# A decoder layer on eight cores: modulation rows inside the partial products, three PSUM banks for the sums, and a weight tile in quarters

### What is the reference?

```python
mod = silu(c) @ w_ada + b_ada
shift, scale, gate = split(mod, 3)
h = rms_norm(x, norm_g) * (1 + scale) + shift      # 2048 wide
z = h @ w_in                                       # 2048 x 5376
q, k, v, g_attn, u, v_s, g_sgu = split(z)
attn = window_attention(q, k, v, sinks) * silu(g_attn)
sgu = u * (tril(w_s) @ layer_norm(v_s) + b_s) * silu(g_sgu)
x = x + gate * (concat(attn, sgu) @ w_out)
out = rms_norm(x, final_g)
```

### What does the change do?

Eight things in the order of the diff: the row of sh2 moves from behind K0 to behind V0; the sums go through three banks (4, 5, 7) in turn, where they had two; u0 is loaded and waited for in quarters; ScalarE copies the scale row for part 1 between two first parts; bank 6 instead of bank 7 takes the columns of scale and shift; the eight products of bl and br come ahead of the last block's transposes; scale row j+1 is computed before group 6 of part j, and its columns before group 7; VectorE scales after its sixth group.

```diff
--- before.py
+++ after.py
@@ -30,7 +30,7 @@
 
 SHM, COM, GTM = 4, 5, 6
 
-SHIFT_AT = {12: 4, 14: 5, 16: 6}
+SHIFT_AT = {12: 4, 14: 5}
 GATE_AT = {23: 0, 28: 1, 30: 2, 33: 3}
 
 OUTS = [(b, h) for h in range(2) for b in range(3)] + [(b, h) for b in range(3, 8) for h in range(2)]
@@ -42,6 +42,11 @@
 
 PARTS = [(j, g) for j in range(3) for g in (0, 2, 1, 3, 4, 5, 6, 7)] + [(3, g) for g in (2, 3, 0, 4, 5, 1, 6, 7)]
 SUMS = [(j, g) for j, g in PARTS if g >= 2]
+
+
+def sum_bank(s):
+
+    return (4, 5, 7)[s % 3]
 
 
 def alike(i):
@@ -253,7 +258,7 @@
              ("g2", 0, ((pe_ada, 14),)), ("gs0", 1, ((pe_ada, 15),)), ("g3", 0, ((pe_ada, 16),)),
              ("gs1", 0, ((pe_ada, 17),)), ("w0", 3, ((pe_g, done(GS0 - 1)),)), ("w1", 2, ((pe_g, done(GS0 - 1)),)),
              ("w2", 1, ((pe_g, done(GS0 + 3)),)), ("w3", 0, ((pe_g, done(OUT0 - 1)),))]
-    QUARTERED = ("q0", "q1", "ga0")
+    QUARTERED = ("q0", "q1", "u0", "ga0")
     d_quarter = {name: [sem("d_%s_%d" % (name, j)) for j in range(4)] for name in QUARTERED}
     tile_at = {}
     uses = [0] * 7
@@ -406,7 +411,9 @@
                 load("sc%d" % j)
                 load_quarter("q0", j)
                 load_quarter("q1", j)
-            for name in ("u0", "u1", "sh0", "sh1", "kv", "sh2", "sh3"):
+            for j in range(4):
+                load_quarter("u0", j)
+            for name in ("u1", "sh0", "sh1", "kv", "sh2", "sh3"):
                 load(name)
             for j in range(4):
                 load_quarter("ga0", j)
@@ -509,7 +516,7 @@
             def first_part(g):
                 for h in range(2):
                     e.wait_ge(pe_sp, 2 * SUMS.index((0, g)) + h + 1)
-                    copy(acc[g - 2][:, sl(h, 512)], bank(4 + h), 0.125).then_inc(act_sp, 1)
+                    copy(acc[g - 2][:, sl(h, 512)], bank(sum_bank(2 * SUMS.index((0, g)) + h)), 0.125).then_inc(act_sp, 1)
 
             square(0)
             for b in range(9):
@@ -525,10 +532,14 @@
             scale(0)
             e.wait_ge(pe_su, 4)
             copy(R.rearrange("p a b -> p (a b)"), pair(2), 0.5).then_inc(act_su, 1)
-            for g in range(2, 8):
-                first_part(g)
             for j in range(1, 4):
+                if j == 1:
+                    for g in range(2, 6):
+                        first_part(g)
                 mod_row(j, SC0 + j + 1, bank(6))
+                if j == 1:
+                    first_part(6)
+                    first_part(7)
                 scale(j)
             e.wait_ge(pe_g, done(0))
             copy(qT[:, 0], pair(0), 0.125).then_inc(act_q, 1)
@@ -654,7 +665,7 @@
             def scale(j):
                 c0 = 16 + 4 * j
                 e.wait_ge(pe_mt, j + 1)
-                stt(modT[:, c0:c0 + 4], bank(7, c0, c0 + 4), 0.5, badaT[:, c0:c0 + 4], ALU.mult, ALU.add).then_inc(dve_mod, 1)
+                stt(modT[:, c0:c0 + 4], bank(6, c0, c0 + 4), 0.5, badaT[:, c0:c0 + 4], ALU.mult, ALU.add).then_inc(dve_mod, 1)
                 e.wait_ge(dve_mod, 2 * j + 1)
                 stt(geff[:, 4 * j:4 * j + 4], modT[:, c0:c0 + 4], 1.0, ngT[:, 4 * j:4 * j + 4],
                     ALU.add, ALU.mult).then_inc(dve_mod, 1)
@@ -670,14 +681,16 @@
                     e.wait_ge(pe_sp, 2 * SUMS.index((j, g)) + h + 1)
                     e.wait_ge(act_sp if j == 1 else dve_sp, 2 * alike(last) + h + 1)
                     a = acc[g - 2][:, sl(h, 512)]
-                    stt(qT[:, g, sl(h, 512)] if j == 3 else a, bank(4 + h), 0.125, a, ALU.mult,
+                    stt(qT[:, g, sl(h, 512)] if j == 3 else a, bank(sum_bank(2 * SUMS.index((j, g)) + h)), 0.125, a, ALU.mult,
                         ALU.add).then_inc(dve_sp, 1)
 
             scale(0)
+            scale(1)
             for j in range(1, 4):
-                scale(j)
                 for g in range(2, 8):
                     add_part(j, g)
+                    if j < 3 and g == 6:
+                        scale(j + 1)
                 if j == 3:
                     e.wait_ge(pe_g, done(1))
                     ts(qT[:, 1], pair(1), 0.125, None, ALU.mult, ALU.bypass).then_inc(dve_q, 1)
@@ -702,7 +715,7 @@
                     ts(V[:, 4:8].rearrange("p a b -> p (a b)"), bank(2 * pr(V1)), 0.5, None, ALU.mult,
                        ALU.bypass).then_inc(dve_v, 1)
             e.wait_ge(pe_mt, SHM + 1)
-            stt(modT[:, 0:16].rearrange("p (j m) -> p j m", j=4), bank(7, 0, 16).rearrange("p (m j) -> p j m", j=4), 0.5,
+            stt(modT[:, 0:16].rearrange("p (j m) -> p j m", j=4), bank(6, 0, 16).rearrange("p (m j) -> p j m", j=4), 0.5,
                 badaT[:, 0:16].rearrange("p (j m) -> p j m", j=4), ALU.mult, ALU.add).then_inc(dve_mod, 1)
             e.wait_ge(dve_mod, 9)
             cp(shc[:, :, 4], modT[:, 0:16]).then_inc(dve_mod, 1)
@@ -887,22 +900,20 @@
                            first and kc < 4, last and kc >= 12)
                 m.then_inc(pe_ada, 1)
 
-            def cols(m, col, n):
+            def cols(m, b, col, n):
 
                 e.wait_ge(act_mr, m + 1)
                 for c in range(4):
-                    i = mm(bank(7, col + n * c, col + n * c + n), modrow[:, m % 2, sl(c)], sel[:, 0:n], True, True)
+                    i = mm(bank(b, col + n * c, col + n * c + n), modrow[:, m % 2, sl(c)], sel[:, 0:n], True, True)
                 return i
 
             def scale_row(j):
                 if j >= 1:
-                    e.wait_ge(act_mr, j)
+                    e.wait_ge(dve_mod, 2 * j - 1)
                 row("sc%d" % j, cact, 6)
 
             def scale_cols(j):
-                if j >= 1:
-                    e.wait_ge(dve_mod, 2 * j - 1)
-                cols(j, 16 + 4 * j, 1).then_inc(pe_mt, 1)
+                cols(j, 6, 16 + 4 * j, 1).then_inc(pe_mt, 1)
 
             for b in range(9):
                 e.wait_ge(dve_xn, b + 1)
@@ -926,20 +937,22 @@
                 if b == 7:
                     e.wait_ge(dve_su, 5)
                     scale_row(0)
+                    e.wait_ge(dve_su, 7)
+                    for g in range(8):
+                        m = mm(pp[2][:, sl(g)], bl[0:2, sl(g)], br[0:2, sl(g)], True, True)
+                    m.then_inc(pe_su, 1)
             scale_cols(0)
-            e.wait_ge(dve_su, 7)
-            for g in range(8):
-                m = mm(pp[2][:, sl(g)], bl[0:2, sl(g)], br[0:2, sl(g)], True, True)
-            m.then_inc(pe_su, 1)
 
             def part_of(j, g):
                 w = tile("q%d" % (g // 4))
                 e.wait_ge(d_quarter["q%d" % (g // 4)][j], 16)
                 n = SUMS.index((j, g)) if g >= 2 else 0
                 for h in range(2):
-                    b = 4 + h if g >= 2 else 2 * g + h
-                    if g >= 2 and n >= 1:
-                        e.wait_ge(dve_sp if SUMS[n - 1][0] else act_sp, 2 * alike(n - 1) + h + 1)
+                    s = 2 * n + h
+                    b = sum_bank(s) if g >= 2 else 2 * g + h
+                    if g >= 2 and s >= 3:
+                        m = (s - 3) // 2
+                        e.wait_ge(dve_sp if SUMS[m][0] else act_sp, 2 * alike(m) + (s - 3) % 2 + 1)
                     for kc in range(4 * j, 4 * j + 4):
                         e.wait_ge(*((dve_h, 3 * j + kc % 4 + 1) if kc % 4 < 3 else (act_h, j + 1)))
                         m = mm(bank(b), w[:, kc, sl(g % 4)], hT[:, kc, 128 + h * 512:640 + h * 512],
@@ -954,12 +967,10 @@
             for i, (j, g) in enumerate(PARTS):
                 if i == 1:
                     e.wait_ge(act_su, 3)
-                if i == 8:
-                    scale_row(1)
-                    scale_cols(1)
-                if i in (16, 24):
-                    scale_row(i // 8)
-                    scale_cols(i // 8)
+                if j < 3 and g == 6:
+                    scale_row(j + 1)
+                if j < 3 and g == 7:
+                    scale_cols(j + 1)
                 part_of(j, g)
 
             def scores(i):
@@ -1011,7 +1022,7 @@
             def terms():
 
                 e.wait_ge(dve_mod, 9)
-                cols(COM, 32, 5)
+                cols(COM, 7, 32, 5)
                 for g in range(2):
                     for half in range(2):
                         mm(bank(7, 56 + g, 57 + g, p=(64 * half, 64 * half + 64)),
@@ -1050,9 +1061,9 @@
                 w = tile(name)
                 begin(g)
                 for kc in range(16):
+                    if name in QUARTERED and j == 0 and kc % 4 == 0:
+                        e.wait_ge(d_quarter[name][kc // 4], 16)
                     if g == GA0:
-                        if kc % 4 == 0:
-                            e.wait_ge(d_quarter[name][kc // 4], 16)
                         shifted(e, kc)
                     for h in range(2):
                         m = mm(bank(2 * pr(g) + h), w[:, kc, sl(j)], hT[:, kc, 128 + h * 512:640 + h * 512],
@@ -1066,7 +1077,7 @@
                 if g in SHIFT_AT:
                     j = SHIFT_AT[g] - SH0
                     if j == 0:
```

(6 more changed lines are left out.)

### What did one profiled run look like?

How to read it: one execution, slowest core, us unless ns; L and a number is a source line. 1 busy time by engine, 2 the same in 40 slices (tenths; PEclk the granted TensorE clock), 3 DMA queues, 4 the chain that set the end, 5 groups by cost and what they waited for, 6 DMA issues and landing times.

```text
span 573.8 us, 9102 instructions; the slowest of 8 cores (566.3 to 573.8 us)
## 1 busy us (share of the span) xinstructions
PE 508.2 (89%) x2954; PEld 238.9 (42%) x2954; DVE 275.9 (48%) x521; ACT 190.2 (33%) x539; POOL 135.0 (24%) x151
## 2 busy tenths in 40 slices
PE   0335798897999999999999999999999999999992
PEld 0333533333444447544444444444444444444441
DVE  2334303454400004745455466567777846755553
ACT  1456451102011003346553343445556254122221
POOL 5121500000000002200100221220002544577672
PEclk9999698898999999999999999999999999999997
DMA  8999999999991899999999469299951960554313
GB/s 235 237 251 236 163 155 159 155 159 157 162 151 24 119 132 149 199 156 161 152 166 158 53 105 142 25 150 166 162 88 35 213 194 2 219 220 148 147 74 146
DMA packets 61712, 85.05 MB, mean 148 GB/s; under 512 B 1418, under 2 KB 57826, under 8 KB 58340
## 3 DMA queue, kind: packets, MB, share of 16 engines
q0 software_dynamic: 55872, 55.58, 69.9%
q1 hardware_dynamic: 4612, 28.33, 13.9%
q10 hardware_dynamic: 1184, 0.57, 0.5%
HBM read 131.66 MB, written 8.39 MB: 244 GB/s over the span
## 4 chain that ended last, share of the span: by engine, by line
PE 69%; DVE 10%; DMA 8%; issue 5%; ACT 4%; POOL 2%; DVEq 1%; ACTq 1%; POOLq 0%; SPq 0%
PE pp L865 67%; DMA qT<-sgu_w 6%; DMA aT<-x 2%; ACT sb_P L565 2%; DVE tnha L616 2%; PE pp L988 1%; DVE aT L616 1%; DVE pp L738 1%; DVE sb_nmax L746 1%; POOL hTa L466 1%; POOL aT L440 1%; DVE hTa L616 1%; DVE sb_lnst L811 1%; ACT tnha L586 1%; DVE mrow L616 1%
## 5 line engine op out<-in xcount | busy, mean ns | idle before, releaser
L865 PE MATMUL pp<-hTa,ring 128*128 128x512 bf16 x768 | 180.5, 391 | 7.8 <-DVE hTa L613 4.3
L865 PEld LDWEIGHTS pp<-hTa,ring 128*128 128x128 bf16 x768 | 74.9, 100 | 106.4 <-issue 34.4
L865 PE MATMUL pp<-ring,aT 128*128 128x512 bf16 x512 | 113.3, 379 | 1.9 <-DVE mrow L616 1.3
L865 PEld LDWEIGHTS pp<-ring,aT 128*128 128x128 bf16 x512 | 49.1, 98 | 60.6 <-issue 4.2
L556 ACT ACTIVATE sb_P<-sb_P,sb_rden 128x128 bf16<-128x128 bf16 x128 | 40.9, 390 | 93.2 <-DVE sb_rden L753 93.2
L865 PE MATMUL pp<-ring,hTa 128*128 128x512 bf16 x256 | 57.6, 379 | 0.0
L565 ACT ACTIVATE sb_P<-pp,sb_nmax 128x129 bf16<-128x129 f32 x128 | 45.5, 370 | 29.8 <-DVE sb_nmax L746 29.8
L466 POOL TENSOR_TENSOR hTa<-hTa 128x512 f32<-128x512 f32 x31 | 51.0, 1662 | 12.9 <-DMA hTa<-x 7.5
L601 ACT ACTIVATE cacta<-hTa 128x512 bf16<-128x512 f32 x32 | 20.2, 631 | 63.9 <-POOL hTa L466 61.5
L865 PEld LDWEIGHTS pp<-ring,hTa 128*128 128x128 bf16 x256 | 24.2, 98 | 31.6 <-issue 4.5
L913 PE MATMUL pp<-sb_ident,aT 128*128 128x128 bf16 x144 | 15.5, 293 | 20.9 <-DVE aT L613 19.7
(11 more groups left out here) (137 smaller groups left out, 540.9 us busy)
## 6 DMA issues: line engine op xcount, KB each, us to landing
ring<-w_ada POOLq DMA_DIRECT2D x9, 2048.0 KB, 41.5
ring<-w_in POOLq DMA_DIRECT2D x5, 2048.0 KB, 46.8
aT<-x SPq DMA_DIRECT2D x9, 1024.0 KB, 10.9
ring<-w_out POOLq DMA_DIRECT2D x4, 2048.0 KB, 23.4
hTa<-x SPq DMA_DIRECT2D x8, 1024.0 KB, 5.0
y<-hTa SPq DMA_DIRECT2D x7, 1024.0 KB, 4.5
ring<-w_in POOLq DMA_DIRECT2D x12, 512.0 KB, 43.0
vn<-w_ada POOLq DMA_DIRECT2D x3, 2048.0 KB, 43.2
```

The costliest lines, as they stand in the source:

```text
L865: return e.matmul(out, lhsT=lhs, rhs=rhs, start=start, stop=stop)
```

### How long did it take before?

| what | value |
|---|---|
| median, three runs | 576.97 us (574.51 to 577.51) |
| profiled execution, its own time | 575.57 us |
| span of its slowest core in the trace | 573.8 us |
| spans of the eight cores | 566.3 to 573.8 us |
| TensorE matmul busy | 508.2 us (89%) |
| VectorE, ScalarE, GpSimd busy | 275.9, 190.2, 135.0 us |
| TensorE share of the chain that ended last | 69% |
| mean granted TensorE clock, slowest core | 0.973 |

### What was predicted before the run?

TensorE was taken to bound this stretch, with the weight stream close behind. Some 16 us by TensorE alone, cut by the stream to 14, less perhaps 1 later, gave 576.97 - 13 = 564 us, range 559 to 571.

### What happened to the run time?

The kernel now needs 1.1% less time.

The changed kernel takes 569.5 us (median), the kernel before 576.4 us on the same chips: ratio 0.9887, 95% interval 0.9855 to 0.9919, about 7 us less. The profiled execution took 567.05 us, and its slowest core, core 2, has a span of 565.5 us.

A forecast was written before the change was run, and what follows sets the result against it.

The forecast's parts named there:

- forecast gain of 13 us: Whole kernel: q ends 14 us earlier, less perhaps 1 us in later stages; 576.97 - 13 = 564 us.
- 7 us of waits: Between q's four parts: TensorE's standstills for the scale row's copy (2.7 us) and hT's scaling (4.3 us) go.
- 4 us of clock: After the standstills in q: TensorE runs slower for a while; avoiding this ends q 4 us earlier by TensorE alone.
- The stream's limit: Late in q: sc3 lands no earlier than 114.3 us, TensorE waits about 3 us, q ends near 136.7 us.
- 3 us for banks: Before most groups of q: waits for a free bank, 0.26 us each; a third bank saves 3 us.
- 2 us for the start: At q's start: bl's and br's products go into the wait for x's last block, saving 2 us.
- the sum of 16 us: End of q by TensorE alone: some 16 us earlier than 150.73 us, from waits, banks, clock and start.
- u0's first product: At the end of q: loading u0 in quarters keeps this product from waiting; no size given.
- the last term of the sum: Stages after q: they keep the gain, less perhaps 1 us where sh3 and ga0 are asked for sooner.
- its way to a slower time: Stages up to ga0: stream-bound, 14 us gained is waited away, later sh2 row costs 4 us; 581 us, chance 0.03.
- the likeliest sum: Whole kernel: q's 14 us less perhaps 1 us later, giving 564 us; chance of over 0.5% faster 0.92.

### Why the forecast of the time held and one term of it failed

The forecast was 564 us with a range of 559 to 571; measured were 569.5 us. The direction and the range were right, and the forecast gain of 13 us became 6.9 us (576.4 to 569.5).

**The main cause of the gain: the scale rows, their copies, columns and the scaling run under q's products instead of between its parts.** That part alone takes the kernel from 576.9 to 563.5 us. With it alone undone, the changed kernel takes 577.4 us instead of 569.5 us. The forecast gave it 7 us of waits and 4 us of clock, 11 us of q's end; with that part alone q ended 12.2 us earlier on the slowest core and 10.1 us earlier in the mean of the eight. The time fell by more, 13.3 us, because the slowest core counts and the cores' spans drew together, from 566.3 to 573.8 us before to 558.6 to 561.5 us.

**The clock was a large share of it, and was forecast too low.** Before the change TensorE stood still twice between two parts, 0.9 and 1.45 us. On the slowest core its granted clock fell after each such pair. The second pair, and the windows behind it (the clock is the first figure behind the busy times of the five engines):

```profile
108.45 1.02 PE L865 MATMUL pp<-sb_sel,mrow 128*128 128x1 f32 x8 [0.91 <-ACT mrow L473]
110.92 9.82 PE L865 MATMUL pp<-hTa,ring 128*128 128x512 bf16 x32 [1.45 <-DVE hTa L613]
```

```profile
110.00:115.00 5.00, 4.08 (x10) 1.48 (x11) 1.39 (x4) 1.25 (x1) 0.00 (x0) 0.50 1.16 160
115.00:120.00 5.00, 5.00 (x21) 2.14 (x20) 1.38 (x2) 0.00 (x0) 0.00 (x0) 0.85 1.18 155
```

Over 85 to 145 us the clock was 0.89 on the slowest core, and 0.89 to 0.92 on all eight. With the rows inside the parts it was 1.00 on seven cores and 0.97 on the other. Sixty microseconds at 0.89 are 6.6 us less of full speed (60 x 0.11, an estimate). From the first product of q to its end the slowest core needed 82.8 us before and 70.4 us with the rows inside, 12.4 us less. The waits in it fell by about 5.6 us (10.1 to 4.5 us); the rest, 6.8 us, is products that took less time, which agrees with the estimate. The forecast's only row for its 4 us of clock was part 1: 8.72 us for the first 32 products, which it set against 7.56 us, four times 1.89. Thirty-two products in one run at full clock take only 7.07 us in the kernel before, and part 2's first 32, above, took 9.82 us.

Not every pair of standstills cost clock. On cores 3 and 7 the second pair, of the same lengths, left the clock at 1.00, and these two cores had the shortest spans, 566.3 and 566.8 us. On core 3:

```profile
105.78 7.49 PE L865 MATMUL pp<-hTa,ring 128*128 128x512 bf16 x32 [1.45 <-DVE hTa L613]
```

**The stream's limit was placed right.** The forecast said that sc3 would land at 114.3 us, that TensorE would be ready near 111 and wait 3 us, and that q would end near 136.7 us. On the slowest core it landed at 114.7, TensorE was ready at 110.0 and waited 4.8 us, and q ended at 136.45 us. In the stretch behind the landing two small errors cancel: the ten groups of products took about 1 us less than forecast, the fallen clock 0.5 us more. On the other cores the wait was 0.7 to 3.2 us.

**The third bank, the early products of bl and br, and the quarters of u0 together bring nothing that can be measured once the rows run inside the parts.** The forecast counted 3 us for banks and 2 us for the start in what TensorE alone would gain, and let the stream, with a wait of about 3 us for sc3, cut the sum of 16 us to 14. With all three left out, and sh2's row in its old place, the time was 563.5 us (ratio 0.9778); with all three in it was 563.4 us (0.9784). Time saved ahead of sc3 is mostly spent waiting for sc3, 3.7 us in the mean with all three and 0.9 us without, and a long wait costs clock besides: 0.59 of full speed in the five microseconds after the one of 4.8 us. u0's first product had no wait to be kept from: in one load it landed at 134.3 us (issued at 70.9, 63.4 us to landing), and TensorE came to it at 138.5 us.

**The step that failed is the last term of the sum, "less perhaps 1 us where sh3 and ga0 are now asked for sooner".** For ga0 the opposite is so: measured against TensorE's need it is asked for later. Moving sh2's row from behind K0 to behind V0 cost 6.8 us when it was the only change (576.9 to 583.7 us), and putting it back gave 6.1 us (569.5 to 563.4 us). ga0's tile goes into sh2's ring slot, so it is only issued when the row is done. The lead over its first product shrank from 15.3 to 10.0 us. TensorE was ready for three of its four quarters too early, and waited 5.3 us on the slowest core and 3.9 us in the mean. The forecast did name this as a cost, 4 us, but only within its way to a slower time, and left it out of the likeliest sum. The trace of before had the numbers for it: the last quarter landed at 234.5 us (issued at 219.0, 15.5 us to landing), and TensorE came to it at about 238.8 us (40 products between 235.8 and 244.45 us, and the quarter is wanted at the fifteenth). A slack of about 4 us stood against a lead cut by 5.3 us.

**The collision was not foreseen.** The load of the gate's bias, 1 MB on SyncE's queue, starts on a signal of TensorE at 218 us, while ga0's last quarters are still on the way. The last quarter then took 20.0 us to land, where it took 15.5 us in the kernel before: 1 us of lead short and 4.5 us of longer load make up the 5.3 us of waits, within 0.2 us (an estimate). With the bias load started one group later and all else as in the changed kernel, the last quarter took 16.9 us, and the time was 565.7 us: 3.1 of the 4.5 us are the collision's, the other 1.4 us stay open. So the late row uses up the slack, and the collision adds to it: the row put back gives 6.1 us, the bias load moved away 3.9 us.

The row of sh2 had no need to wait for its tile: in the changed kernel it landed at 192.3 us (issued at 172.7, 19.6 us to landing), and its old place comes about 9 us later.

What stays open: how the third bank, the early products and the quarters share the 3.3 us that they bring q's end forward when the rows stay between the parts, and whether any of them would pay if sc3 came earlier. Neither was tried. With only the third bank taken out of the changed kernel, q's end came 2.4 us later and the time was 570.7 us, 1.2 us more, which the intervals don't resolve. The quarters were never tried by themselves. Why one pair of standstills lowers the clock and the same pair on another core does not stays open too.

### What carries over to other kernels?

When a load reuses the slot of a tile, moving the last use of that tile moves the load: before such a move, compare the last landing with the moment of need, and look at which other queue's transfers start in that interval. Work that shortens the way to a point where a full stream of weights decides pays only up to that point. Short standstills between long bursts of products are worth more than their own length where the granted clock falls after them, so they are best filled first.

### What did the runs show of the hardware?

Two standstills of 0.9 and 1.45 us with a short product between them were followed, on the slowest core of the kernel before, by a granted clock of 0.50 of full speed at 110 to 115 us, which is 1.2 instead of 2.4 GHz, and of 0.85 in the next five microseconds. The same two standstills on two other cores left it at 1.00. Single waits of 1.05 and 1.26 us, with products all around them, left it at 1.00 in the kernel with the rows inside the parts. Of the single waits for sc3 in that kernel, those of 1.2 to 1.7 us on three cores left it at 1.00 from 85 to 145 us, and one of 3.1 us was followed by 0.71 at 115 to 120 us.

A queue that was already full did not speed up when asked earlier: sc3 was issued 6.8 us sooner and landed 0.4 us later. In the changed kernel the busy share of the DMA engines, as the profile counts it, stood at 1.11 to 1.19 in every five microseconds from 60 to 120 us.
